# The last expert's value row in two pieces, four diagonal tiles, and filler matmuls at the end of an expert sum

**Profile.** How to read it: one execution, slowest core, us unless ns; L and a number is a source line. 1 busy time by engine, 2 the same in 40 slices (tenths; PEclk the granted TensorE clock), 3 DMA queues, 4 the chain that set the end, 5 groups by cost and what they waited for, 6 DMA issues and landing times.

```text
span 374.5 us, 4452 instructions; the slowest of 8 cores (369.6 to 374.5 us)
## 1 busy us (share of the span) xinstructions
PE 272.9 (73%) x1488; PEld 169.1 (45%) x1488; DVE 243.5 (65%) x568; ACT 147.8 (39%) x372; POOL 105.8 (28%) x111
## 2 busy tenths in 40 slices
PE   6799899987998979996446876097662555657554
PEld 2666465666786746884233332063220332223232
DVE  2688896799799788884883446953439734333353
ACT  1732333794776522245252323332322522222233
POOL 2000000272683000176415344055332263340000
PEclk9999999998999999997858589779655585556996
DMA  7999999999999999699999999999999999999980
GB/s 169 314 340 332 337 335 327 340 329 349 294 312 340 318 341 320 245 275 298 336 330 334 332 340 332 340 333 333 326 331 338 336 317 338 328 340 334 325 285 33
DMA packets 18330, 117.55 MB, mean 314 GB/s; under 512 B 2178, under 2 KB 2178, under 8 KB 6530
## 3 DMA queue, kind: packets, MB, share of 16 engines
q0 software_dynamic: 9648, 67.11, 53.9%
q1 hardware_dynamic: 8514, 50.08, 40.9%
q10 hardware_dynamic: 146, 0.07, 0.1%
HBM read 117.00 MB, written 0.26 MB: 313 GB/s over the span
## 4 chain that ended last, share of the span: by engine, by line
DMA 56%; PE 20%; DVE 13%; issue 4%; ACT 3%; POOL 2%; SPq 1%; POOLq 0%; DVEq 0%; ACTq 0%
DMA ring<-in_experts,expert 19%; DMA ring_more<-in_experts,expert 8%; DMA ring<-in_experts,half_row 8%; DMA ada_wide<-in_ada 5%; PE bank L1593 5%; DMA ada_early<-in_ada 5%; DMA wa_raw<-in_w_a 4%; DMA ada_raw<-in_ada 4%; DMA wqo_raw<-in_w_qo 3%; PE bank L1228 2%; POOL ring L542 2%; PE bank L1229 1%; PE bank L1296 1%; PE bank L1230 1%; DVE ada_raw L821 1%
## 5 line engine op out<-in xcount | busy, mean ns | idle before, releaser
L1593 PE MATMUL bank<-ring,diag 128*64 128x256 f32 x352 | 68.1, 530 | 50.0 <-ACT diag L790 47.9
L1196 DVE CUSTOM_DVE_ANT_0 dot_junk<-ring,h_tok 128x1024 f32<-128x1024 f32 x44 | 53.4, 1224 | 59.3 <-DMA ring<-in_experts,expert 56.1
L1593 PEld LDWEIGHTS bank<-ring,diag 128*64 128x64 f32 x352 | 35.9, 187 | 86.3 <-issue 83.1
L542 POOL DMA_INDIRECT ring<-in_experts,expert x41 | 46.1, 1125 | 100.3 <-PE bank L1593 57.3
L1593 PE MATMUL bank<-ring_more,diag 128*64 128x256 f32 x160 | 32.4, 526 | 29.3 <-ACT diag L790 29.3
L786 ACT ACTIVATE gelu<-dots 128x1 f32<-128x1 f32 x64 | 12.9, 201 | 93.7 <-DVE dots L1196 93.5
L1196 DVE CUSTOM_DVE_ANT_0 dot_junk<-ring_more,h_tok 128x1024 f32<-128x1024 f32 x20 | 24.3, 1224 | 29.8 <-DMA ring_more<-in_experts,expert 29.6
L1593 PEld LDWEIGHTS bank<-ring_more,diag 128*64 128x64 f32 x160 | 15.8, 182 | 45.8 <-issue 44.3
L542 POOL DMA_INDIRECT ring_more<-in_experts,expert x20 | 22.2, 1109 | 36.7 <-PE bank L1593 34.9
L500 POOL TENSOR_TENSOR wv_lo<-wv_raw,wv_hi 128x512 fp32r<-128x512 f32 x5 | 7.2, 1452 | 76.1 <-DVE score L922 69.0
L790 ACT ACTIVATE diag<-half_sum,coef 128x64 f32<-128x64 f32 x64 | 22.3, 348 | 13.3 <-PE bank L1593 11.6
(11 more groups left out here) (300 smaller groups left out, 515.6 us busy)
## 6 DMA issues: line engine op xcount, KB each, us to landing
wa_raw<-in_w_a SPq DMA_DIRECT2D x8, 896.0 KB, 14.8
ada_raw<-in_ada SPq DMA_DIRECT2D x6, 1024.0 KB, 17.6
ada_early<-in_ada SPq DMA_DIRECT2D x6, 1024.0 KB, 19.6
wqo_raw<-in_w_qo SPq DMA_DIRECT2D x8, 512.0 KB, 14.3
wout<-in_wout SPq DMA_DIRECT2D x4, 1024.0 KB, 13.3
ada_side<-in_ada SPq DMA_DIRECT2D x4, 1024.0 KB, 16.2
wq<-in_wq SPq DMA_DIRECT2D x4, 1024.0 KB, 17.5
wg<-in_g SPq DMA_DIRECT2D x4, 1024.0 KB
```

The lines of the kernel that those rows point to most:

```text
L542: pool.indirect_dma_start(out=ring_slot(n), out_offset=None, in_=experts, in_offset=bass.IndirectOffsetOnAxis(ap=expert[:, pair, k:k + 1], ...
L1196: V.tensor_tensor_reduce(out=dot_junk[:, n % 2, :], in0=ring_slot(n)[:, 0:D], in1=h2_tok[:, :], scale=1.0, scalar=0.0, op0=ALU.mult, op1=A ...
L1593: ins = mm(y_bank[k][below(half), 0:D // 4], diag[:, n % 2, :], v[:, c], start=(n == 0), stop=(n == SLOTS - 1))
```

**Old kernel.**

| | us |
|---|---|
| median of 3 runs | 369.82 (369.57 to 371.45) |
| profiled execution, slowest core (core 2) | span 374.5 |
| spans of the 8 cores in that execution | 369.6 to 374.5 |
| PE, DVE, ACT busy in the span | 272.9, 243.5, 147.8 |
| DMA, mean over the span | 314 GB/s |

**Computes.**

```python
a = jnp.einsum('nd,nkd->nk', xb, u_tab[eb])
return jnp.einsum('nk,nkd->nd', gb * jax.nn.gelu(a, approximate=False), v_tab[eb])
...
x = x + g2[:, None] * _peer(h2, w_peer_q[l], peer_sub_keys[l], peer_u[l], peer_v[l])
return _rmsnorm(x, final_g)
```

**Patch.** The v half of slot 63 is gathered as two quarter rows with a semaphore each, so that there are seven gathers for the last three slots where there were six. The column sets of the two banks are changed so that bank 0 needs only the first quarter row and bank 1 the second; host code orders g2 and the final gain to match. There are four diagonal buffers. After slot 60 TensorE waits for the diagonal of slot 62 and runs six more filler calls before it goes on to slot 61. In the end part VectorE forms the gained output per column set instead of over both, the first of them ahead of the second set's work, and squares and sums the second set itself, where ScalarE did both.

```diff
--- before.py
+++ after.py
@@ -64,6 +64,7 @@
 ROUTE_SLOT = 5
 SLOTS = PAIRS * P_TOPK
 APART = 3
+DIAGS = 4
 WHOLE = SLOTS - APART
 
 
@@ -189,7 +190,7 @@
     ada_row = at("ada_row", [P, 2 * P], A4 + 36000)
     att = at("att", [P, PAIRS, A_DH], A4 + 33952)
     att_sq = at("att_sq", [P, PAIRS, A_DH], A4 + 34976)
-    diag = at("diag", [P, 2, OWN], A4 + 38048)
+    diag = at("diag", [P, DIAGS, OWN], A4 + 38048)
 
     def packer(start, end):
 
@@ -245,8 +246,8 @@
     first_f = late("first_f", [P, 2])
     expert_f = late("expert_f", [P, P_TOPK])
     expert = late("expert", [P, PAIRS, P_TOPK], u32)
-    half_f = late("half_f", [P, 2, APART])
-    half_row = late("half_row", [P, 2, APART], u32)
+    part_f = late("part_f", [P, 2 * APART + 1])
+    part_row = late("part_row", [P, 2 * APART + 1], u32)
     top_neg = late("top_neg", [P, PAIRS])
     gate_sum = late("gate_sum", [P, PAIRS])
     gate = late("gate", [P, PAIRS, P_TOPK])
@@ -543,15 +544,21 @@
                                         in_offset=bass.IndirectOffsetOnAxis(ap=expert[:, pair, k:k + 1], axis=0)
                                         ).then_inc(S(f"ring_in{n % RING}"), 16)
 
-            for half in range(2):
-                for n in range(WHOLE, SLOTS):
-                    if half == 0:
-                        pool.wait_ge(S("added"), n - RING + 1)
-                    full = S(f"v_in{n - WHOLE}") if half else S(f"ring_in{n % RING}")
-                    at_row = bass.IndirectOffsetOnAxis(ap=half_row[:, half, n - WHOLE:n - WHOLE + 1], axis=0)
-                    pool.indirect_dma_start(out=ring_slot(n)[:, half * D:(half + 1) * D], out_offset=None,
-                                            in_=experts.rearrange("n (a d) -> (n a) d", a=2), in_offset=at_row
-                                            ).then_inc(full, 16)
+            def part_gather(n, part, pieces, start, full):
+
+                row = bass.IndirectOffsetOnAxis(ap=part_row[:, part:part + 1], axis=0)
+                width = 2 * D // pieces
+                pool.indirect_dma_start(out=ring_slot(n)[:, start:start + width], out_offset=None,
+                                        in_=experts.rearrange("n (a d) -> (n a) d", a=pieces), in_offset=row
+                                        ).then_inc(S(full), 16)
+
+            for n in range(WHOLE, SLOTS):
+                pool.wait_ge(S("added"), n - RING + 1)
+                part_gather(n, n - WHOLE, 2, 0, f"ring_in{n % RING}")
+            for n in range(WHOLE, SLOTS - 1):
+                part_gather(n, APART + n - WHOLE, 2, D, f"v_in{n - WHOLE}")
+            for k in range(2):
+                part_gather(SLOTS - 1, 2 * APART - 1 + k, 4, D + k * (D // 2), f"v_in{APART - 1 + k}")
 
         @block.scalar
         def _(act):
@@ -785,14 +792,14 @@
                 act.wait_ge(S("dot"), n + 1)
                 own.do(A(gelu[:, n:n + 1], dots[:, n:n + 1], ACT.Gelu))
                 own.do(A(coef[:, n:n + 1], gelu[:, n:n + 1], ACT.Copy, scale=gate[:, pair, k:k + 1]))
-                if n >= 2:
-                    act.wait_ge(S("added"), n - 1)
-                A(diag[:, n % 2, :], half_sum[:, 0:OWN], ACT.Copy, scale=coef[:, n:n + 1]).then_inc(S("diag"), 1)
+                if n >= DIAGS:
+                    act.wait_ge(S("added"), n - DIAGS + 1)
+                A(diag[:, n % DIAGS, :], half_sum[:, 0:OWN], ACT.Copy, scale=coef[:, n:n + 1]).then_inc(S("diag"), 1)
 
             own.do(A(warm[:, :], ones[:, 0:1], ACT.Sqrt))
-            for k, c in enumerate(quarters):
-                act.wait_ge(S("y_end"), k + 1)
-                A(dot_junk[:, 0, c], y_end[:, c], ACT.Square, accum_out=y_ms[:, k:k + 1]).then_inc(S("y_sq"), 1)
+            act.wait_ge(S("y_end"), 1)
+            A(dot_junk[:, 0, quarters[0]], y_end[:, quarters[0]], ACT.Square, accum_out=y_ms[:, 0:1]
+              ).then_inc(S("y_sq0"), 1)
             act.wait_ge(S("sq_sum"), 3)
             A(y_rs[:, :], sum_bank[:, 0:1], ACT.Sqrt, scale=1.0 / D, bias=eps[:, :]).then_inc(S("root"), 1)
 
@@ -1144,11 +1151,15 @@
                                               in1=picked[:, 1, ranks], op0=ALU.mult, op1=ALU.add))
                 own.do(V.tensor_copy(expert[:, p, new:n], expert_f[:, new:n]))
                 if p == PAIRS - 1:
-                    for half in range(2):
-                        own.did(V.tensor_scalar(half_f[:, half, :], expert_f[:, P_TOPK - APART:], 2.0, float(half),
-                                                ALU.mult, ALU.add))
+                    apart, last = expert_f[:, P_TOPK - APART:], expert_f[:, P_TOPK - 1:]
+                    own.did(V.tensor_scalar(part_f[:, 0:APART], apart, 2.0, None, ALU.mult))
+                    own.did(V.tensor_scalar(part_f[:, APART:2 * APART], apart, 2.0, 1.0, ALU.mult, ALU.add))
                     own.settle()
-                    own.do(V.tensor_copy(half_row[:, :, :], half_f[:, :, :]))
+                    for k in range(2):
+                        own.did(V.tensor_scalar(part_f[:, 2 * APART - 1 + k:2 * APART + k], last, 4.0, 2.0 + k, ALU.mult,
+                                                ALU.add))
+                    own.settle()
+                    own.do(V.tensor_copy(part_row[:, :], part_f[:, :]))
 
             def route(p):
 
@@ -1209,12 +1220,17 @@
                     gates(p + 1)
 
             dve.wait_ge(S("end_out"), 4)
+            dve.wait_ge(S("dot"), SLOTS)
             for k, c in enumerate(quarters):
                 dve.wait_ge(S("y_done"), k + 1)
                 own.do(V.tensor_tensor(y_end[:, c], y_bank[k][:, 0:D // 4], g2_bc[:, c], ALU.mult))
                 V.tensor_tensor(y_end[:, c], y_end[:, c], x2_tok[:, c], ALU.add).then_inc(S("y_end"), 1)
-            dve.wait_ge(S("y_end"), 2)
-            own.did(V.tensor_tensor(y_gain[:, :], y_end[:, :], fg_bc[:, :], ALU.mult))
+                dve.wait_ge(S("y_end"), k + 1)
+                if k == 1:
+                    V.tensor_tensor_reduce(out=dot_junk[:, 1, c], in0=y_end[:, c], in1=y_end[:, c], scale=1.0, scalar=0.0,
+                                           op0=ALU.mult, op1=ALU.add, accum_out=y_ms[:, 1:2]).then_inc(S("y_sq1"), 1)
+                own.did(V.tensor_tensor(y_gain[:, c], y_end[:, c], fg_bc[:, c], ALU.mult))
+
             dve.wait_ge(S("root"), 3)
             own.do(V.reciprocal(y_rs[:, :], y_rs[:, :]))
             V.tensor_scalar(y_gain[:, :], y_gain[:, :], y_rs[:, :], None, ALU.mult).then_inc(S("out_ready"), 1)
@@ -1577,8 +1593,8 @@
             pe.wait_ge(S("end_out"), 1)
             for kb in range(KB):
 
-                ins = mm(end_bank[0][below(kb // 4), (kb % 4) * P:(kb % 4 + 1) * P], x2[:, kb, :], ident[:, :], start=True,
-                         stop=True)
+                c = kb // 4 * (D // 4) + kb % 2 * P
+                ins = mm(end_bank[0][below(kb % 4 // 2), c:c + P], x2[:, kb, :], ident[:, :], start=True, stop=True)
             ins.then_inc(S("end_rows"), 1)
 
             def add_experts(n):
@@ -1587,11 +1603,13 @@
                 pe.wait_ge(S("diag"), n + 1)
                 if n >= WHOLE:
                     pe.wait_ge(S(f"v_in{n - WHOLE}"), 16)
-                for k, c in enumerate(quarters):
+                for k in range(2):
+                    if k and n == SLOTS - 1:
+                        pe.wait_ge(S(f"v_in{APART}"), 16)
                     for half in range(2):
-                        v = ring_slot(n)[:, D + half * D // 2:D + (half + 1) * D // 2]
-                        ins = mm(y_bank[k][below(half), 0:D // 4], diag[:, n % 2, :], v[:, c], start=(n == 0),
-                                 stop=(n == SLOTS - 1))
+                        c = D + k * (D // 2) + half * (D // 4)
+                        ins = mm(y_bank[k][below(half), 0:D // 4], diag[:, n % DIAGS, :], ring_slot(n)[:, c:c + D // 4],
+                                 start=(n == 0), stop=(n == SLOTS - 1))
                     if n == SLOTS - 1:
                         ins.then_inc(S("y_done"), 1)
                 if n < SLOTS - 1:
@@ -1626,9 +1644,12 @@
                 add_experts(n)
                 if WHOLE - 6 <= n < WHOLE:
                     fill(1 if n < WHOLE - 1 else 5)
+                if n == WHOLE - 1:
+                    pe.wait_ge(S("diag"), SLOTS - 1)
+                    fill(6)
 
             for k in range(2):
-                pe.wait_ge(S("y_sq"), k + 1)
+                pe.wait_ge(S(f"y_sq{k}"), 1)
                 ins = mm(sum_bank[:, 0:1], half_sum[:, :], y_ms[:, k:k + 1], start=(k == 0), stop=(k == 1))
             ins.then_inc(S("sq_sum"), 1)
 
@@ -1669,7 +1690,8 @@
-    row = lambda valid: np.concatenate([a["c"].reshape(-1), valid, b_in[0, mv], b_ada[5 * D:], a["final_g"]])[None, :]
+    ends = np.arange(D).reshape(2, 2, D // 4).transpose(1, 0, 2).reshape(D)
+    row = lambda valid: np.concatenate([a["c"].reshape(-1), valid, b_in[0, mv], b_ada[5 * D:][ends], a["final_g"][ends]])[None, :]
...
```

(6 more changed lines are left out.)

**Predicted.** The end was taken as bound by a chain of last v halves, TensorE's slots 61 to 63, then VectorE and ScalarE; the other 360 us by expert gathers. 369.8 - 0.7 + 0.4 = 369.5 us, range 368.4 to 370.8.

**Outcome.** New time over old: 1.0039, so close to no change.

| | before | after |
|---|---|---|
| median, 22 runs each, interleaved | 371.11 us | 372.11 us |
| ratio, with 95% interval | 1 | 1.0039 [1.0024, 1.0055] |
| slowest core's span in the profile | 374.5 us | 369.5 us |
| first matmul of slot 61 after VectorE's last dot, median of 8 cores | 0.16 us | 1.90 us |
| VectorE's wait from its last dot to bank 0, median of 8 cores | 3.6 us | 4.4 us |

The ratios are estimated from the executions in the chip's fast state alone, so they are not the quotients of the medians. The change made the kernel slower by 0.39%, which is 1.4 us (0.0039 x 371.1; the interval is 0.9 to 2.0 us). The two profiles are single executions, and their spans differ the other way, so the stretch behind the last dot is compared, core by core, and not the span. There the change costs 8.6 - 7.3 = 1.3 us, which accounts for the measured loss.

What follows compares the result with a forecast made beforehand.

Steps and rivals of the forecast that it cites:

- the end part: After the last adds: the first gained output on VectorE ahead of the second column set was to lose about 0.4 us.
- the gain of 0.7 us from the clock: Last three slots: fillers keep TensorE's clock full, slots take about 0.9 us instead of 1.5, bank 0 near 367.6, not 368.3.
- The delay: Ahead of slot 61: the six filler calls run until about 365.3, so slot 61 starts 1.1 us later than before.
- the clock stays up behind the fillers: Last three slots: the clock was estimated to stay full, as TensorE idles only about 0.5 us ahead of the fillers.
- the rest is off the path: The other 360 us: limited by the expert gathers, which ask for the same bytes; split and four diagonal buffers have no price.
- The other side: Strongest way to slower: the clock falls anyway, fillers delay slot 61 by 1.1 us, end part adds 0.4, giving 371.3 us.

**Why the prediction was wrong.**

The prediction was 369.5 us from a base of 369.8, no change that matters, with 368.4 to 370.8 as its range. Measured was a kernel slower by 0.39% [0.24%, 0.55%], or 371.3 us from the same base, beyond the range, though within the 0.5% that had a chance of 0.80.

**The main cause.** Six filler calls that start when the diagonal of slot 62 is ready hold TensorE for 2.8 us, but the first v half lands 0.4 to 1.7 us after that diagonal (before, median 1.2). The fillers that began with that diagonal were still running when the real data was there. The adds therefore start late: the first matmul of slot 61 came 0.16 us after VectorE's last dot before, and 1.90 us after it (medians of eight cores). Run back to back the adds win part of that back (2.5 us from their start to bank 0, where 3.3 was usual), and bank 0 is done 0.8 us later. The six calls put into the kernel before, with nothing else of the change, made it slower by 0.29% [0.07%, 0.51%], some 1.1 us. The changed kernel without them measured a ratio of 1.0005 [0.9979, 1.0032] to the kernel before, and twelve calls in the place of six in the changed kernel brought it to a ratio of 1.0118 [1.0061, 1.0176] to the kernel before, with VectorE's wait for bank 0 at 6.9 us instead of 4.4.

**The step that failed: the gain of 0.7 us from the clock.** The prediction took from core 2, the slowest and the only one it read, that the three last adds run at the 1.2 GHz level (4.50 us for 24 entries, granted clock 0.50), and forecast 0.9 us for each of them at full clock instead of 1.5. Core 2 was the exception. In the other seven cores of the same execution the granted clock of this stretch was 1.00 before the change, and TensorE waited for the v halves, as a rule one every 1.25 us. There was no slow clock to cure, only a wait for DMA, which no filler shortens. Where the term said 0.7 us gained, 0.8 us was lost in the median core. On core 2 too the term was too large. In the changed kernel slot 61 starts 2.84 us after the diagonal of slot 62, and bank 0 follows 2.53 us later (medians). From that diagonal's 362.57 this puts bank 0 at 367.94, an estimate, where it was 368.36: a gain of 0.4 us, which the 0.4 us lost in the end part cancels.

**The delay was priced on the same core.** The 1.1 us by which the fillers were to put slot 61 later was counted from core 2's own landing, 1.6 us after the diagonal of slot 62. Median to median it was 1.7 us.

**Right for the last three slots: the clock stays up behind the fillers.** In the stretch ahead of bank 0 the granted clock fell to 0.50 in 5 of 32 cores of the four kernels without the six extra calls (the kernel before, the changed one without them, that one with the old end part too, and the kernel before with the new end part), and in none of 32 cores of the four kernels with six or twelve. The slow clock costs such a core some 0.9 us there (in core 2 of the kernel before bank 0 came 4.2 us after the start of slot 61, in the median core 3.3). So about one core in six has something to save, while in the median core slot 61 starts some 1.7 us later. The fillers did nothing for falls further ahead: in the last 7 us before slot 61 the clock was also at 0.50, and back at 1.00 by the start of slot 61, in 5 of 32 cores without the extra calls and in 5 of 32 with them. The Trainium skill, in "TensorE: Matmul & The Clock Gate", section "What's actually happening", says that the gate follows how busy TensorE has recently been, in a window that runs free of the kernel. That allows one program to lose the clock in some cores and keep it in others, and these traces agree so far, 5 of 32; the window itself no run here shows.

**Right: the end part.** Forming the first gained output on VectorE ahead of the second column set was priced at about 0.4 us of loss. From VectorE's first operation of the end part to the issue of the output took 3.70 us before and 4.09 after, and in the changed kernel with the old end part put back alone it was 3.7 us in every core again. In device time the effect could not be resolved: with the new end part alone the kernel before measured a ratio of 0.9996 [0.9972, 1.0019].

**Right: the rest is off the path.** With the fillers and the end part undone, and the quarter rows, bank columns, four diagonal buffers and index work kept, the ratio was 1.0000 [0.9977, 1.0024]. Four diagonal buffers took ScalarE's idle time ahead of the diagonals from 13.3 to 2.1 us and moved nothing that shows in the time: the expert rows set the pace (in core 2 before, VectorE idled 88.5 us ahead of its dot products for gathers to land). One thing was missed: where DMA sets the pace, bank 0 came 2.9 us after the start of slot 61 with the quarter rows and 3.3 without them; behind the six fillers it was 2.5 in the median either way.

**The other side was named with the right time and the wrong mechanism.** The strongest way to a slower kernel was to be a clock that falls in spite of the fillers, leaving their delay and the end part, 371.3 us. The clock stayed full; the delay and the end part were the usual case and not the unlucky one. The sum over medians, 0.8 for bank 0 and 0.4 for the end part, gives 1.2 us, inside the measured 0.9 to 2.0.

**What to carry to other kernels.**

The page shows the slowest of the cores, and what made it the slowest may be its alone: before a clock or a wait read there is priced, look at the same stretch in the others. Fillers behind which real work waits are free only up to the landing of that work's data, so count them to end before the earliest landing: here it came 0.4 to 1.7 us after their start, in the median 1.2. At 0.46 us a call the median leaves room for two and the earliest for none, where six were put. A smaller dose was not tried, nor whether it would hold the clock. And an operation taken off the last step (here the gained output, which cost 0.4 us) by moving it ahead of a second chunk pays only if the engine would have idled there.

**What the runs showed of the hardware that was not expected.**

The length of TensorE's idle time alone did not tell whether its clock would fall. In the four kernels without the six extra calls, eight of 32 cores idled over 2 us ahead of slot 61: after 2.10, 2.26, 2.35, 2.36 and 2.41 us of idle time the three slots ran at 0.50 for most of the way, after 2.04, 2.11 and 2.32 us at full clock. Every core that had idled less kept the clock there. Nor did the fall come at a fixed point: in the five cores it came between 0.3 us before the first matmul of slot 61 and 1.7 us after it. In the kernel before, core 0 idled 2.04 us ahead of slot 61 and went on at full clock, core 2 idled 2.10 us and ran at 0.50. In the changed kernel without fillers core 6 idled 2.32 us and kept the clock (16 entries in 1.95 us), core 3 idled 2.41 us and lost it (3.48 us). Timelines, core 0 of the kernel before, then cores 6 and 3 of the changed kernel without fillers:

```profile
364.86 1.08 PE L1593 MATMUL bank<-ring,diag 128*64 128x256 f32 x8 [2.04 <-DMA ring<-in_experts,half_row]
...
366.16 2.32 PE L1593 MATMUL bank<-ring,diag 128*64 128x256 f32 x16 [0.22 <-DMA ring<-in_experts,half_row]
```

```profile
359.73 1.08 PE L1611 MATMUL bank<-ring,diag 128*64 128x256 f32 x8 [2.32 <-DMA ring<-in_experts,part_row]
...
360.98 1.95 PE L1611 MATMUL bank<-ring,diag 128*64 128x256 f32 x16 [0.17 <-DMA ring<-in_experts,part_row]
...
362.33 1.08 PE L1611 MATMUL bank<-ring,diag 128*64 128x256 f32 x8 [2.41 <-DMA ring<-in_experts,part_row]
...
363.62 3.48 PE L1611 MATMUL bank<-ring,diag 128*64 128x256 f32 x16 [0.21 <-DMA ring<-in_experts,part_row]
```

The quarter row is worth something that no time resolved. Where DMA paces the adds at full clock, the slots 62 and 63 took 2.31 or 2.32 us with a half row at the end and 1.95 us with two quarter rows, which I read as the first bank of the last slot no longer waiting for the whole v half (the bank columns were changed for that, and both came in together). That is 0.36 us, 0.1% of the kernel, and it is there only without the six fillers; with them, in the changed kernel, the three slots run as one block of 2.81 us and wait for nothing.
